# GpSimd's weight split: the high half as a tensor-scalar operation, the unit loop written out

## What was changed

The high half was the product of the stage and a broadcast column of ones, a tensor-tensor operation; now it is a tensor-scalar operation that multiplies twice by a one held in a column of the same tile. The result and its rounding to fp32r are the same, and the low half is as before. The loop over FFN units, which ran on a counter with waits worked out from it, is written out as 32 splits with constant waits.

```diff
-            def split(u, du=0, ds=0, dj=0):
+            def split(u):
 
                 s = u % 2
-                pool.wait_ge(w_stage[s], 16 * (u // 2 + 1) + ds)
+                pool.wait_ge(w_stage[s], 16 * (u // 2 + 1))
                 if u >= 2:
-                    pool.wait_ge(job_done, last_job(u - 2) + 1 + dj)
-
-                pool.tensor_tensor(w_sp[:, s, 0, :], stage[:, s, :], ones[:, 0:1].to_broadcast([P, UN]),
+                    pool.wait_ge(job_done, last_job(u - 2) + 1)
+
+                pool.tensor_scalar(w_sp[:, s, 0, :], stage[:, s, :], ones[:, 0:1], ones[:, 0:1], ALU.mult,
                                    ALU.mult).then_inc(w_hi_done, 1)
-                pool.wait_ge(w_hi_done, u + 1 + du)
+                pool.wait_ge(w_hi_done, u + 1)
                 pool.tensor_tensor(w_sp[:, s, 1, :], stage[:, s, :], w_sp[:, s, 0, :].bitcast(F32),
                                    ALU.subtract).then_inc(w_split, 1)
 
             def split_ffn(u0):
-                for n in range(3):
+                for n in range(32):
                     split(u0 + n)
-                with pool.Fori(0, NCHUNK - 2) as i:
-                    for n in (3, 4):
-                        split(u0 + n, du=i * 2, ds=i * 16, dj=i * 10)
-                split(u0 + 31)
```

## The computation

```python
def sq_relu_ffn(h, w1, w2):                  # w1 1024 x 4096, w2 4096 x 1024
    return jnp.square(jax.nn.relu(h @ w1)) @ w2
...
xp = xp + mp                                 # mp: the mixer's output
...
xp = xp + sq_relu_ffn(rms_norm(xp, norm_ffn_g[i]), w_ffn1[i], w_ffn2[i])
```

## The kernel as it stood

| what | value |
|---|---|
| device time, median of 3 (lowest to highest) | 3030.0 us (3027.14 to 3030.51) |
| the profiled execution: span | 3034.6 us |
| TensorE (PE) busy | 2819.9 us, 93% |
| VectorE (DVE) busy | 1368.5 us, 45% |
| ScalarE (ACT) busy | 745.4 us, 25% |
| GpSimd (POOL) busy | 1036.0 us, 34% |
| high half, line 1702, shortest/median/longest of 93 | 3.599/3.601/5.052 us |
| low half, line 1705, shortest/median/longest of 93 | 4.537/4.641/5.658 us |
| GpSimd idle ahead of line 1702, until TensorE is done | 1613.2 us in 88 waits |
| TensorE waits on VectorE's xT (line 349) | 7.4 us in 30 waits, longest 0.3 us |
| TensorE waits on line 1705 | 19.8 us in 1 wait, at the start |
| granted TensorE clock, mean of the span; from 900 to 1500 us | 0.957; 1.00 |

### One profiled run, no edit

How to read it: one execution, slowest core, us unless ns; L and a number is a source line. 1 busy time by engine, 2 the same in 40 slices (tenths; PEclk the granted TensorE clock), 3 DMA queues, 4 the chain that set the end, 5 groups by cost and what they waited for, 6 DMA issues and landing times.

```text
span 3034.6 us, 38739 instructions
## 1 busy us (share of the span) xinstructions
PE 2819.9 (93%) x16281; PEld 2558.3 (84%) x16281; DVE 1368.5 (45%) x1908; ACT 745.4 (25%) x1227; POOL 1036.0 (34%) x359
## 2 busy tenths in 40 slices
PE   5999999989999999999978677789999999999998
PEld 4998744479899999999966677667899999999998
DVE  5113488735433323323348999533453323333234
ACT  3111477721110010100125562245311100100101
POOL 4332344404333334333332223480133334333431
PEclk7999999979999999999989888899999999999999
DMA  5110300011111111111111100210111111111111
GB/s 173 42 42 29 113 1 1 1 58 42 42 42 55 41 41 41 55 41 41 53 61 34 36 28 28 35 26 1 59 55 42 42 41 41 46 51 41 41 42 58
DMA packets 96239, 134.02 MB, mean 44 GB/s; under 512 B 17393, under 2 KB 81969, under 8 KB 95634
## 3 DMA queue, kind: packets, MB, share of 16 engines
q1 hardware_dynamic: 95570, 115.41, 12.1%
q10 hardware_dynamic: 576, 17.30, 1.4%
HBM read 113.16 MB, written 18.73 MB: 43 GB/s over the span
## 4 chain that ended last, share of the span: by engine, by line
PE 73%; DVE 17%; ACT 5%; issue 4%; SPq 1%; DMA 0%; POOL 0%; another core or an unknown queue 0%; DVEq 0%; ACTq 0%; POOLq 0%
PE PS L261 58%; DVE reach L1354 2%; DVE reach L1355 2%; PE PS L1222 2%; PE PS L1184 2%; PE PS L854 1%; PE PS L823 1%; DVE xT L349 1%; DVE hnf L474 1%; DVE rbuf L338 1%; ACT rbuf L318 1%; ACT hid L320 1%; PE PS L1198 1%; DVE pair L872 1%; PE PS L1125 1%
## 5 line engine op out<-in xcount | busy, mean ns | idle before, releaser
L261 PE MATMUL PS<-h,w_sp 128*128 128x352 f32 (+1 forms) x5256 | 893.5, 330 | 111.4 <-ACT Z L1270 52.9
L261 PEld LDWEIGHTS PS<-h,w_sp 128*128 128x128 f32 (+1 forms) x5256 | 873.2, 193 | 124.0 <-ACT Z L1270 54.7
L1702 POOL TENSOR_TENSOR w_sp<-stage,ones 128x2048 fp32r<-128x2048 f32 x93 | 339.1, 3647 | 1670.2 <-PE PS L261 1613.2
L261 PE MATMUL PS<-hid,w_sp 128*128 128x352 f32 x4608 | 756.4, 324 | 7.4 <-DVE xT L349 7.4
L261 PEld LDWEIGHTS PS<-hid,w_sp 128*128 128x128 f32 x4608 | 743.4, 188 | 16.1 <-DVE xT L349 16.1
L261 PE MATMUL PS<-hz,w_sp 128*128 128x352 f32 x3456 | 567.7, 323 | 0.0
L261 PEld LDWEIGHTS PS<-hz,w_sp 128*128 128x128 f32 x3456 | 558.7, 188 | 0.0
L1705 POOL TENSOR_TENSOR w_sp<-stage,w_sp 128x2048 fp32r<-128x2048 f32 x93 | 468.3, 5035 | 7.3
L349 DVE TENSOR_TENSOR xT<-PS,xT 128x1056 f32<-128x1056 f32 x256 | 319.0, 1256 | 336.2 <-PE PS L261 336.2
L318 ACT ACTIVATE rbuf<-rbuf 128x1056 f32<-128x1056 f32 x64 | 69.7, 1089 | 1247.6 <-DVE rbuf L338 1247.6
L338 DVE SCALAR_TENSOR_TENSOR rbuf<-PS,rstd 128x1056 f32<-128x1056 f32 x64 | 80.5, 1258 | 505.6 <-PE PS L261 505.5
(11 more groups left out here) (262 smaller groups left out, 2289.0 us busy)
## 6 DMA issues: line engine op xcount, KB each, us to landing
stage<-in_w_ffn SPq DMA_DIRECT2D x64, 1024.0 KB, 5.1
stage<-in_w_in_even SPq DMA_DIRECT2D x10, 1024.0 KB, 5.0
stage<-in_w_in_odd SPq DMA_DIRECT2D x10, 1024.0 KB, 5.0
x_spill<-xT ACTq DMA_DIRECT2D x2, 4224.0 KB, 11.9
xT<-x_spill ACTq DMA_DIRECT2D x2, 4224.0 KB, 12.7
xtok<-in_x_prompt SPq DMA_DIRECT2D x8, 512.0 KB, 7.4
stage<-in_w_out_even SPq DMA_DIRECT2D x4, 1024.0 KB, 9.1
stage<-in_w_out_odd SPq DMA_DIRECT2D x4, 1024.0 KB, 13.4
```

Source lines behind the costliest of these rows:

```text
L261: mm = pe.matmul(out[0:m, c, :], lhs, rhs(k, b)[:, c * CH:(c + 1) * CH], start=(k == 0 and n == 0), stop=(k == nk - 1 and n == 2))
L1702: pool.tensor_tensor(w_sp[:, s, 0, :], stage[:, s, :], ones[:, 0:1].to_broadcast([P, UN]), ALU.mult).then_inc(w_hi_done, 1)
```

## On the chip

The kernel now needs 4.1% more time.

The kernel after the change takes 3155.94 us (median of 4 runs, 3147.8 to 3161.79) against 3029.3 us before (median of 4): a ratio of 1.0412, 95% interval 1.0392 to 1.0432, so 4% slower. The forecast was 3127 us with a range up to 3142: the side and the collision were foreseen, the size was not. The profiled execution has a span of 3158.4 us against 3034.6.

A forecast was written before the change was run, and what follows sets the result against it. TensorE was taken to bound the two FFN stages. About 3.3 us more per chunk, 15 chunks in each of two FFNs, adds 99 us, less about 2 us at the first split: from 3030 to 3127 us, range 3095 to 3142.

The forecast's parts named there:

- the side: Whole kernel: slower by over 0.2%, given a chance of 0.84.
- the collision: In each FFN chunk, GpSimd's low half starts before VectorE's subtraction into hid and delays it; TensorE waits about 3.3 us more.
- the two engines hold each other off, and whoever starts first goes first: VectorE's subtraction and GpSimd's split operations: whichever comes first delays the other; the subtraction would end near 1048.8.
- the high half would take 2.1 to 2.3 us: GpSimd's high half of each split, 2048 elements as a tensor-scalar operation: 2.1 to 2.3 us, an estimate.
- About 3.3 us more of waiting in each of 30 chunks, 99 us: TensorE's wait on VectorE's addition into xT, 15 chunks in each of two FFNs: about 3.3 us more each, 99 us.
- a longer wait costs its own length and no more: FFN chunks: TensorE resumes when the xT addition ends, near 1050.0 instead of 1046.73; no further cost was counted.
- only the first split would give time back, 2 us: Start of the kernel: the first split, on which TensorE waits, gives back about 2 us.
- the written-out loop adds nothing: FFN units' loop on GpSimd: writing it out adds nothing on the path.

## Review

### Why the prediction was right in its collision and wrong in its size

The main cause: the faster high half moved GpSimd's low half ahead of a subtraction of VectorE that sits on the path to TensorE. With GpSimd made to do the low half after that subtraction, and nothing else different, the changed kernel takes 3005.8 us instead of 3155.9.

- **That the two engines hold each other off, and whoever starts first goes first: right.** The subtraction, with both inputs in SBUF, went from 1.26 to 4.47 us, ending 1.1 us after the low half; the addition into xT, with one input in PSUM, kept its 1.26 us. With the low half cut into two operations the subtraction took 2.29 us, so it is held off for one operation. The Trainium skill, "SBUF — State Buffer", section "Who interferes with whom", says that a VectorE instruction with two SBUF inputs contends with a GpSimd instruction that reads SBUF, and that issue order decides who blocks; the trace agrees, with these 1.26, 2.29 and 4.47 us.
- **That the high half would take 2.1 to 2.3 us: right, though just below the estimate.** Its median is 2.07 us. The estimate was scaled up from an operation of the same form on 1024 elements, which took 1.13 us.
- **About 3.3 us more of waiting in each of 30 chunks, 99 us: right.** The waits of TensorE on xT went from 7.4 to 104.1 us, 96.7 us more.
- **That a longer wait costs its own length and no more: wrong, and the step that failed.** The prediction had TensorE resume when the addition into xT was done, and its sum had no term for what follows. Behind about 3.46 us of idling TensorE's clock fell to half: the 4608 matmuls of the down tiles were busy for 807.8 us instead of 756.4, a term of 51.4 us that the sum put at nothing without a reason. With twenty extra matmuls in the wait, so that TensorE idled 0.3 us there, the clock stayed at 1.00, the matmuls took 756.0 us, and the kernel took 3102.4 us. The Trainium skill, "TensorE: Matmul & The Clock Gate", section "What's actually happening", calls the throttled state the default, which activity releases; the granted clock of 0.50 behind the waits, and of 1.00 with the waits filled, agrees.
- **That only the first split would give time back, 2 us: wrong, too small and in the wrong place.** At the first split TensorE waited 20.9 us after the change instead of 19.8, and 18.2 to 20.1 in four other kernels with the tensor-scalar operation, so no gain shows there. Elsewhere about 24 us came back, 19.4 of them between the two FFNs, where the faster high half holds VectorE off for less: at one split VectorE's chain was held up by 4.8 us instead of 7.7, and TensorE's wait at its end, for a tile that ScalarE evicts, fell from 11.7 to 8.7 us. The rest, 4.8 us ahead of the waits in the first FFN, is less than the 12.5 us by which traces of one program differ up to there. With GpSimd's low half put back behind VectorE's subtraction the gain stands by itself: 3005.8 us against 3029.5.
- **That the written-out loop adds nothing: right.** Alone it gave 3031.3 us, a ratio of 1.0007 with an interval of 0.9995 to 1.0019.

The terms close: 96.7 us of waits, plus 51.4 us of slow matmuls, less 24 us saved elsewhere, make the 123.8 us by which the span grew. The prediction's 99 us less 2 us missed one term upward by 51 us and one downward by 22 us.

### What to carry to other kernels

Before an engine off the path is made faster, read in the timeline what its next operation will run into: the two engines here held each other off in the order in which they started, and that order had 0.2 us of room. Where the order matters, fix it with a wait; here that turned the 4% loss into a gain of 0.7%. Price a new wait of TensorE as the wait and the slow matmuls behind it, here half as much again, and look at the granted clock behind a wait of the length in question.

### What was not expected of the hardware

- What TensorE loses in clock by idling is not in proportion to how long it idles, and not the same behind equal waits. With waits of 1.28 us per chunk the down tiles' matmuls were busy for 756.3 us in all, as without them; with 3.46 us for 807.8, every wait being followed by slow matmuls. With waits of about 1.9 us it was 785.7: in 18 of 28 chunks the 108 matmuls behind the wait took 19.2 us, in the other ten 17.7.
- A row's mean of a pipelined matmul is no price for one more: the mean is 323 ns, but ten in a row took 1.77 us and twenty 3.38 us, 0.17 to 0.18 us each.
- One trace is too few to price a single operation at the start of the kernel: the first high half took 5.21 us as a tensor-scalar operation in one trace, but 3.33 to 3.83 in four others with the same operation; as a tensor-tensor operation it took 4.35 and 3.78. The later ones take 2.07 and 3.60 us by the median.
